# Norms at the ends of two transformer layers, done by groups of tiles, and the last dense chunk summed tile by tile

### What is the reference?

```python
for layer in range(DEPTH):
    ...
    h = modulate(rmsnorm(x, ffn_norm[layer]), shift, scale)
    x = x + (1 + gate) * peer(h, peer_w_q[layer], peer_sub_keys[layer], peer_u[layer], peer_v[layer])
    if layer == N_A_LAYERS - 1:
        kv = shared_kv(x, c, kv_norm, kv_ada_w, kv_ada_b, kv_w, f_bias)   # rmsnorm, modulate, h @ w_kvf
return rmsnorm(x, final_norm)
```

### Which lines change?

At the end of layer 0, tiles 0 and 1 are normed as a group of their own and their query inputs are made ahead of the dense sums; their transposes go ahead of those for keys and values, and rows 3 to 6 are loaded once their slot is free. In every chunk of L716 the order is tile, then row block, and the last chunk signals tile 2 by itself, so that each dense tile is gated and added alone. At the end of layer 1 the final norm goes in three groups (tile 0, tile 1, tiles 2 and 3), tile 0 is written out after 500 of the 512 steps of the gathered tiles, and each output tile is stored by its own transfer.

```diff
--- before.py
+++ after.py
@@ -100,9 +100,12 @@
 GELU1_AT = (22, 24)
 GATES0_END = (66, 92)
 GATES1_END = 190
+END0_AT = 2 * PER_TILE - 12
 ADA_END = 24
 HOT_ROW = (7, 8)
 PLACE = (1, 0, 2, 3)
+KV_GROUPS = (slice(0, 2), slice(2, 4))
+END_GROUPS = (slice(0, 1), slice(1, 2), slice(2, 4))
 
 
 LATER = ([("v", n) for n in range(A_FREE)] +
@@ -236,6 +239,7 @@
         dsel = rows[:, 0, NT * SLOTS:D].rearrange("p (d c s) -> p d c s", d=DENSE, c=2)
         sel_T = hT[:, 0:3, 0:DT]
         sums = hs[:, 2:4, :]
+        xd = hs[:, 2:4, :]
 
         kq_head = [ring[:, 11:13, :].rearrange("p a (b t) -> p a b t", b=2),
                    ring[:, 14:16, :].rearrange("p a (b t) -> p a b t", b=2)]
@@ -324,7 +328,7 @@
         staged, weighed = sem("staged"), sem("weighed")
         g_put = [sem(f"g_put{b}") for b in range(2)]
         g_got_back = [sem(f"g_got_back{b}") for b in range(G_BUFS)]
-        y_ok, stored = sem("y_ok"), sem("stored")
+        sum_ok, out_ok, stored = sem("sum_ok"), [sem(f"out_ok{n}") for n in range(NT)], sem("stored")
 
         block = ctx.enter_context(nc.Block())
 
@@ -436,11 +440,10 @@
             weights(C_DENSE0, N_CHUNKS)
             dense(1, N_CHUNKS)
             out_tiles = out.rearrange("(t p) d -> p t d", p=P)
-            sp.wait_ge(y_ok, FEW)
-            sp.dma_start(out_tiles[:, 0:FEW, :], xs[:, 0:FEW, :]).then_inc(stored, 16)
-            sp.wait_ge(y_ok, NT)
-            sp.dma_start(out_tiles[:, FEW:NT, :], xs[:, FEW:NT, :]).then_inc(stored, 16)
-            sp.wait_ge(stored, 32)
+            for tile in range(NT):
+                sp.wait_ge(out_ok[tile], 1)
+                sp.dma_start(out_tiles[:, tile, :], xs[:, tile, :]).then_inc(stored, 16)
+            sp.wait_ge(stored, 16 * NT)
 
 
         @block.tensor
@@ -710,13 +713,15 @@
                 if n >= W_PAIRS:
                     pe.wait_ge(weighed, W_PAIRS * L + n - W_PAIRS + 1)
                 d_ready(pe, p)
-                for b in range(2):
-                    for d in range(DENSE):
+                for d in range(DENSE):
+                    for b in range(2):
                         for half in range(2):
                             mm = pe.matmul(ps[4 + 2 * d + half], act_s[:, act_slot(n) + b, d * P:(d + 1) * P],
                                            d_v[p % DSLOTS][:, b, half * 512:(half + 1) * 512],
                                            start=(n == 0 and b == 0), stop=(n == PAIRS - 1 and b == 1),
                                            skip_group_check=True)
+                    if n == PAIRS - 1 and d == 0:
+                        mm.then_inc(sum_ok, 1)
                 mm.then_inc(d_used[p % DSLOTS], 1)
 
             def selected_T(L):
@@ -786,8 +791,9 @@
             pe.wait_ge(q_out[0], 2 * LISTS)
             dense_experts(0)
 
+            transposes("mix1", h_mix, lambda t: pe.wait_ge(n_h["mix1"], t + 1), range(0, 2), banks=0)
             transposes("kv", hs, lambda t: pe.wait_ge(n_h["kv"], t + 1))
-            transposes("mix1", h_mix, lambda t: pe.wait_ge(n_h["mix1"], t + 1), banks=0)
+            transposes("mix1", h_mix, lambda t: pe.wait_ge(n_h["mix1"], t + 1), range(2, NT), banks=0)
             forget()
             project_values()
             pe.wait_ge(n_hT["mix1"], 2 * NT)
@@ -1013,13 +1019,19 @@
                 act.wait_ge(n_ms[name], n)
                 act.activation(stat[:, 1, tiles], stat[:, 0, tiles], ACT.Sqrt).then_inc(n_rt[name], 1)
 
+            def group_root(L, name, n, tiles):
+
+                for tile in range(tiles.start, tiles.stop):
+                    act.wait_ge(x_ffn[L], tile + 1)
+                    squares(name, range(tile, tile + 1))
+                roots(name, tiles, n + 1)
+
             def mix_input():
 
-                act.wait_ge(x_ffn[0], NT)
-                squares("kv", range(NT))
-                roots("kv", slice(0, NT), 1)
+                group_root(0, "kv", 1, KV_GROUPS[1])
+                copies("mix1", hqT, range(0, 2), banks=0)
                 copies("kv", hT)
-                copies("mix1", hqT, banks=0)
+                copies("mix1", hqT, range(2, NT), banks=0)
 
             def project_values():
 
@@ -1114,9 +1126,13 @@
                     "p (r n) -> p r n", r=hi - lo), name)
             load_rows(0, 3, "rows_a")
             load_rows(7, 8, "rows_a")
+            group_root(0, "kv", 0, KV_GROUPS[0])
+            for n in range(PAIRS - DSLOTS, PAIRS):
+                if pos_v(0, n) % DSLOTS == 2:
+                    d_done(act, pos_v(0, n))
+            load_rows(3, 7, "rows_b")
             for n in range(PAIRS - DSLOTS, PAIRS):
                 d_done(act, pos_v(0, n))
-            load_rows(3, 7, "rows_b")
             load(fw, f_w, "fw")
             mix_input()
             forget()
@@ -1130,9 +1146,8 @@
             norm("ffn1", hT, x_mix[1], N_SQ + 2 * (NT - 1), slice(1, NT), 2, 0)
             rest_scores(1)
             dense_experts(1)
-            act.wait_ge(x_ffn[1], NT)
-            squares("fin", range(NT))
-            roots("fin", slice(0, NT), 1)
+            for n, tiles in enumerate(END_GROUPS):
+                group_root(1, "fin", n, tiles)
 
 
         @block.vector
@@ -1177,39 +1192,58 @@
                 dve.wait_ge(n_sq[name], count)
                 dve.tensor_scalar(stat[:, 0, tiles], stat[:, 0, tiles], 1.0 / D, EPS, ALU.mult, ALU.add).then_inc(n_ms[name], 1)
 
-            def output(tiles, count):
-
-                dve.wait_ge(n_rt["fin"], count)
+            def output(n, tiles):
+
+                dve.wait_ge(n_rt["fin"], n + 1)
                 me(dve.reciprocal(stat[:, 0, tiles], stat[:, 1, tiles]))
                 me.sync()
                 dve.wait_ge(ld["gainf"], 16)
                 for t in range(tiles.start, tiles.stop):
                     dve.scalar_tensor_tensor(xs[:, t, :], xs[:, t, :], stat[:, 0, t:t + 1], rows[:, F_GATE0, :],
-                                             ALU.mult, ALU.mult).then_inc(y_ok, 1)
-
-            def mix_input(name, into):
+                                             ALU.mult, ALU.mult).then_inc(out_ok[t], 1)
+
+            def mix_input(name, into, tiles):
 
                 a_row, b_row = {"kv": (KV_SCALE, KV_SHIFT), "mix1": (SCALE, SHIFT)}[name]
-                for t in range(NT):
+                for t in range(tiles.start, tiles.stop):
                     me(dve.scalar_tensor_tensor(into[:, t, :], xs[:, t, :], stat[:, 0, t:t + 1], rows[:, a_row, :],
                                                 ALU.mult, ALU.mult))
-                    if t:
+                    if t > tiles.start:
                         me.sync(1)
                         dve.tensor_tensor(into[:, t - 1, :], into[:, t - 1, :], rows[:, b_row, :],
                                           ALU.add).then_inc(n_h[name], 1)
                 me.sync()
                 dve.tensor_tensor(into[:, t, :], into[:, t, :], rows[:, b_row, :], ALU.add).then_inc(n_h[name], 1)
 
+            def roots_back(n):
+
+                tiles = KV_GROUPS[n]
+                dve.wait_ge(n_rt["kv"], n + 1)
+                me(dve.reciprocal(stat[:, 0, tiles], stat[:, 1, tiles]))
+                me.sync()
+
             def mix_inputs():
 
-                mean_squares("kv", slice(0, NT), NT)
-                dve.wait_ge(n_rt["kv"], 1)
-                me(dve.reciprocal(stat[:, 0, :], stat[:, 1, :]))
+                early, late = KV_GROUPS
+                mean_squares("kv", early, early.stop)
+                roots_back(0)
                 dve.wait_ge(ld["rows_a"], 32)
+                mix_input("mix1", h_mix, early)
+                end_dense(0)
                 dve.wait_ge(ld["rows_b"], 16)
-                me.sync()
-                mix_input("kv", hs)
-                mix_input("mix1", h_mix)
+                mix_input("kv", hs, early)
+                mean_squares("kv", late, late.stop)
+                roots_back(1)
+                mix_input("kv", hs, late)
+                mix_input("mix1", h_mix, late)
+
+            def outputs():
+
+                mean_squares("fin", END_GROUPS[1], END_GROUPS[1].stop)
+                end_dense(1)
+                output(1, END_GROUPS[1])
+                mean_squares("fin", END_GROUPS[2], END_GROUPS[2].stop)
+                output(2, END_GROUPS[2])
 
             def in_proj():
                 me(dve.memset(cu[:, :, 0:2], 0.0))
@@ -1427,14 +1461,15 @@
 
             def end_dense(L):
 
-                for n in range(PAIRS - DSLOTS, PAIRS):
-                    d_done(dve, pos_v(L, n))
                 for d in range(DENSE):
-                    me(dve.tensor_tensor(big[:, 8 + d, :], dense_acc[d], rows[:, F_GATE[L], :], ALU.mult))
-                for d in range(DENSE):
-                    me.sync(DENSE - 1 - d)
+                    if d == 0:
+                        dve.wait_ge(sum_ok, L + 1)
+                    else:
+                        d_done(dve, pos_v(L, PAIRS - 1))
```

(11 more changed lines are left out.)

### What did one profiled run look like?

The page is one execution under the profiler, slowest core; times in us unless marked ns, Lnnn a source line. Parts: engine busy times, 40 slices in busy tenths (PEclk is TensorE's granted clock), DMA queues, the critical chain, the costliest instruction groups (busy, mean ns, idle before and its releaser), DMA issues.

```text
span 3474.4 us, 33203 instructions
## 1 busy us (share of the span) xinstructions
PE 2976.1 (86%) x11580; PEld 2026.2 (58%) x11580; DVE 2192.2 (63%) x4190; ACT 566.4 (16%) x1341; POOL 1329.0 (38%) x1028
## 2 busy tenths in 40 slices
PE   8898899986578988889979988899955899878897
PEld 6446667765544655555455557578855456546543
DVE  0214889957974766376631324889699976674766
ACT  0101111114730000000022331111057100000000
POOL 0000311344874665264400000312658636664663
PEclk9999999998788999999989979999977999999998
DMA  8224568998789999799911105566987989999997
GB/s 330 73 73 169 200 228 308 377 383 328 243 324 377 396 406 378 285 404 411 372 78 66 44 25 180 219 209 225 414 300 251 342 312 411 406 402 349 405 410 298
DMA packets 261060, 991.36 MB, mean 285 GB/s; under 512 B 24752, under 2 KB 57904, under 8 KB 227376
## 3 DMA queue, kind: packets, MB, share of 16 engines
q0 software_dynamic: 147456, 536.94, 41.1%
q1 hardware_dynamic: 109856, 438.33, 33.3%
q10 hardware_dynamic: 3600, 14.18, 1.0%
HBM read 970.32 MB, written 19.04 MB: 285 GB/s over the span
## 4 chain that ended last, share of the span: by engine, by line
PE 53%; DMA 22%; DVE 16%; issue 5%; ACT 2%; POOL 1%; SPq 1%; DVEq 0%; ACTq 0%; POOLq 0%
PE psum L716 17%; PE psum L704 15%; DMA wring<-in_d 7%; PE psum L539 6%; DMA big<-in_v,idx 5%; PE psum L505 5%; DVE hs L1406 3%; DMA big<-in_u,idx 3%; DMA rows<-in_d 3%; PE psum L613 2%; DVE rows L1450 2%; PE psum L586 2%; DMA wring<-in_wstream 2%; DVE big L1396 2%; POOL big L1681 1%
## 5 line engine op out<-in xcount | busy, mean ns | idle before, releaser
L1681 POOL DMA_INDIRECT big<-in_u,idx x512 | 616.2, 1203 | 1585.8 <-DVE idx L1317 799.9
L1681 POOL DMA_INDIRECT big<-in_v,idx x512 | 712.6, 1392 | 524.1 <-DVE hs L1406 419.4
L1406 DVE SCALAR_TENSOR_TENSOR hs<-big,dots,hs 128x1024 f32<-128x1024 f32 x512 | 645.6, 1283 | 222.3 <-DMA big<-in_v,idx 220.7
L1396 DVE CUSTOM_DVE_ANT_0 big<-big,hs 128x1024 f32<-128x1024 f32 x512 | 618.6, 1224 | 245.7 <-DMA big<-in_u,idx 239.4
L704 PE MATMUL psum<-hT,wring 128*128 128x256 f32 x2752 | 632.0, 390 | 105.6 <-DMA wring<-in_d 105.6
L704 PEld LDWEIGHTS psum<-hT,wring 128*128 128x128 f32 x2752 | 536.9, 196 | 212.6 <-issue 129.4
L716 PE MATMUL psum<-wring,big 128*128 128x512 f32 x1360 | 597.8, 595 | 22.5 <-DMA wring<-in_v 18.9
L716 PEld LDWEIGHTS psum<-wring,big 128*128 128x128 f32 x1360 | 259.1, 191 | 332.1 <-issue 306.4
L922 ACT ACTIVATE big<-psum 128x512 f32<-128x512 f32 x128 | 76.4, 597 | 1612.9 <-PE psum L704 1612.8
L704 PE MATMUL psum<-hT,rows 128*128 128x256 f32 x1344 | 305.2, 386 | 38.3 <-DMA rows<-in_d 38.3
L743 PE MATMUL psum<-rows 128*128 128x128 f32 x1024 | 191.5, 364 | 158.5 <-DVE rows L1455 154.0
(11 more groups left out here) (184 smaller groups left out, 2421.5 us busy)
## 6 DMA issues: line engine op xcount, KB each, us to landing
wring<-in_wstream SPq DMA_DIRECT2D x105, 1024.0 KB, 4.9
wring<-in_d SPq DMA_DIRECT2D x86, 1024.0 KB, 8.1
wring<-in_v SPq DMA_DIRECT2D x85, 1024.0 KB, 9.4
rows<-in_v SPq DMA_DIRECT2D x43, 1024.0 KB, 9.3
rows<-in_d SPq DMA_DIRECT2D x42, 1024.0 KB, 8.0
big<-spread SPq DMA_DIRECT2D x16, 1024.0 KB, 26.8
rows<-in_wstream SPq DMA_DIRECT2D x11, 1024.0 KB, 6.8
big<-in_wfirst SPq DMA_DIRECT2D x8, 1024.0 KB, 22.3
```

The source lines that it names most:

```text
L1396: dve.tensor_tensor_reduce(buf, buf, hs[:, t, :], 1.0, 0.0, ALU.mult, ALU.add, dots[:, t, s:s + 1]).then_inc(g_used, 1)
L1406: dve.scalar_tensor_tensor(total, ring[:, q % RING, :], dots[:, t, s:s + 1], total, ALU.mult, ALU.add).then_inc(g_used, 1)
L1681: pool.indirect_dma_start(ring[:, q % RING, :], None, table, bass.IndirectOffsetOnAxis(ap=idx[:, t, s:s + 1], axis=0)).then_inc(g_got[q % ...
```

### What were the times without the change?

| | |
|---|---|
| median of 3 runs | 3486.82 us (3478.45 to 3495.56) |
| the profiled execution: its time, its span | 3476.23 us, 3474.4 us |
| mean granted TensorE clock | 0.928 of full speed |
| busy: TensorE, VectorE, ScalarE, GpSimd | 86%, 63%, 16%, 38% of the span |
| chain that ended last | PE 53%, DMA 22%, DVE 16%, issue 5% |
| DMA | 991.36 MB, mean 285 GB/s |

### What did the forecast say?

TensorE and VectorE were taken to bound, in turn, both seams where the change acts. Layer 0's 12 us and a net 5.5 at the end of layer 1 sum to 17.5 off 3486.8: 3469.3 us, range 3461 to 3479.

### Faster or slower?

The kernel now needs 0.56% less time.

| | before | after |
|---|---|---|
| median of the runs (9 each) | 3485.58 us | 3465.56 us |
| lowest to highest | 3475.80 to 3495.56 | 3457.44 to 3473.66 |
| ratio, 95% interval | | 0.9944 (0.9929 to 0.9958) |
| the profiled execution: its time, its span | 3476.23, 3474.4 us | 3464.10, 3462.3 us |
| mean granted TensorE clock | 0.928 | 0.932 |

What follows compares the result with a forecast made beforehand.

Steps and rivals of the forecast that it cites:

- Layer 0 forecast: End of layer 0, last dense product to forget product: less VectorE work left behind, forget product starting 12 us earlier, near 1767.7.
- 1.9 us for the last transpose and copy: End of layer 0: final item counted behind the last dense product, before the forget product starts, 1.9 us.
- the forecast's price of 2.35 each: End of layer 0: each modulated tile costs VectorE 2.35 us; two are made while TensorE is on its last chunk.
- The strongest way to slower: Layer 0's forget and value products: TensorE kept at lower clock, up to 62 us lost, ending near 3531; slower 0.03.
- 4.5 us of arithmetic: End of layer 1, tile 1 ready to last output tile: 11.1 us instead of 15.6, so 4.5 gained.
- The store term: Program end: span ends 4.1 us after the last store's issue instead of 5.8, with less ahead of it, 1.7 gained.
- The early output of tile 0: Layer 1's gather loop: puts 2.2 us of work there, mostly in gaps, so 0.7 us is lost again.

### Why was the prediction right, and where its terms were off?

The main cause of the measured gain, 0.56% or about 20 us, is work taken off two serial stretches, where one engine waits for the next: VectorE makes part of the normed tiles ahead of the last sums, and ScalarE's squares and root shrink. That took off 11.0 us between the last dense product of layer 0 and the forget product, and 7.4 us between tile 1 being ready and the end of the program, of which about 1.7 came back as a longer gather loop ahead of it. Putting back the old sequence at layer 0 alone left a ratio of 0.9974 to the old kernel, putting it back at layer 1 alone 0.9966, where the full change has 0.9944. The order of products inside a chunk, put back alone, left 0.9946, so it had no part that shows.

**The time forecast, 3469.3 us in a range of 3461 to 3479.** Measured 3465.56. The forecast saved 17.5 us; the two ends, each undone by itself, gave back about 18 by the ratios, each to within 4 to 5 us. The traces hold 11.0 us at layer 0 and 5.8 net at layer 1 (7.5 at the end less 1.7 in the gather loop), together 16.8. The 3 us between that and the difference of the medians lie within the interval of the ratio (about 15 to 25 us) and have no known cause.

**Layer 0 forecast at 12 us: right in its arithmetic, 1.0 us too high in the profiled execution.** The forecast counted what VectorE still has to do behind the last product: one sum, two tiles, a second root, four tiles. That part came out at 17.3 us for a counted 17.2. The term that was off is the last one, 1.9 us for the last transpose and copy, taken from the old kernel: it was 3.3 us. There the 16 last transposes took 3.67 us at a granted clock of 0.56, nearly the lower of TensorE's two levels (1.2 and 2.4 GHz), where the old kernel's took 2.2 at 1.00. The same instructions in a kernel that differs only in its stores at the end got 1.00 and a seam of 19.2 us instead of 20.6; the old sequence took 31.6 us with the clock at 1.00 there and 32.7 with it low. Taken like for like, the change is worth 12.1 (both low) to 12.4 us (both high). Moving the two early tiles behind the sums cost 4.7 us at equal clock, which is the forecast's price of 2.35 each. That the array's clock is withheld by default and released by activity is in the Trainium skill, TensorE: Matmul & The Clock Gate, section Part 1: The HAM clock gate; the trace agrees: 14.6 us of idle time in the old kernel were followed by transposes at a granted clock of 0.50, the lower level.

```profile
1763.06 1.97 PE L485 MATMUL psum<-kc,hs 128*128 128x128 f32 x8 [14.59 <-DVE hs L1198]
```

**The strongest way to slower in the forecast, 62 us lost because scattered transposes leave TensorE at its lower clock through the forget and value products: it did not come.** The clock was low in parts of the scattered transposes, but 1.00 through the forget and value products of the changed kernel (62.6 us in a row), as in the old one from its forget product on.

**End of the program: 4.5 us of arithmetic and 1.7 of store forecast, 4.8 and 2.7 measured.** From tile 1 ready to the last output it took 10.7 us for a counted 11.1. The store term was undersized: the forecast allowed 4.1 us behind the last output, it took 3.1. With two stores put back alone it took 5.9. Ahead of the last 512 KB there were 1.5 MB issued a microsecond before, against 512 KB.

**The early output of tile 0, forecast to cost 0.7 us in the gather loop: the size was too small and the cause another.** The forecast held that most of its 2.2 us of VectorE work falls into gaps, and counted no cost for its store there. The work did fall into gaps: with tile 0's output made in the loop and stored only at the end, the last 11 steps took 18.7 us, against 18.2, 19.1 and 18.6 in three kernels without either. With the 512 KB store issued in the loop they took 20.0 to 20.3 us in four kernels, 1.7 more by medians. The DMA engines were full there (408 to 411 GB/s in all eight traces), and the store took 11.3 us to land instead of 2.6. So the store is what cost time: the last gathered row, on which tile 1 hangs, took 11.5 to 12.3 us to land with it and 9.8 to 11.1 without it. With tile 0's output and store moved behind the loop the stretch there grew by only 0.6 us, as VectorE stands idle 1.3 us anyway for the square of tile 1. This piece, alone of the change, bought nothing that the runs show. The net gain at layer 1 was forecast at 4.5 + 1.7 - 0.7 = 5.5 us, and the same terms measured 4.8 + 2.7 - 1.7 = 5.8. Two sizes wrong by 1.0 us each, at the last store and in the loop, cancelled; that the sum held better than its terms is luck.

### What carries over to other kernels?

Where one engine finishes a long accumulation and a chain of norm, modulation and transposes waits on it, count the serial operations behind the last product; work on tiles that were finished earlier can go ahead of it at its full price, here 2.35 us a tile. At the end, store each finished tile by itself: with 1.5 MB queued ahead of the last store the span ended 5.9 us after the last output, with 512 KB 3.1. But look at what the DMA engines are doing when an early store goes out: at 411 GB/s in a loop that hangs on its loads, 512 KB cost about 1.7 us there, while the 2 us of VectorE work ahead of it cost nothing that showed.

### What was not expected of the hardware?

The same transposes at the same place took 1.09 us for eight in one execution and about twice as long in others, with granted clocks of 1.00 and 0.56 to 0.61 in the stretch, in programs with the same instructions there. The changed sequence got the low clock in four of its five traces; what decides it, these traces don't show. So this stretch can be 1.1 to 1.4 us longer or shorter between executions, and a comparison of two single traces at that size has to look at the clock first. The profiled run of the old kernel was 9 us quicker than its median: the difference of two profiled spans, 12.1 us, understated a gain of 20.
